# Layer 0's modulation split between TensorE and VectorE, and two first tiles run chunk by chunk

**Trace summary.** One profiled execution on the slowest core, in us unless ns is written; L12 is line 12 of the kernel. 1 busy time (PEld: TensorE's weight loads), 2 busy tenths in 40 slices (PEclk: granted clock), 3 DMA queues, 4 the chain that ended last, 5 costly groups with the idle time before them and its releaser, 6 DMA issues.

```text
span 1774.1 us, 22142 instructions; the slowest of 8 cores (1759.5 to 1774.1 us)
## 1 busy us (share of the span) xinstructions
PE 1694.8 (96%) x8681; PEld 1417.9 (80%) x8681; DVE 868.0 (49%) x1300; ACT 550.2 (31%) x843; POOL 539.6 (30%) x471
## 2 busy tenths in 40 slices
PE   6799999999999998898999999999999999889997
PEld 1688888888788887888888888888888888678885
DVE  0655553665423333778622224656532223469982
ACT  1333322111233111223322223343311112268872
POOL 0433331111012122323234443333321111148863
PEclk9899999999999999989999999999999999989999
DMA  8454556666466656978464554666563445756631
GB/s 270 149 174 158 170 162 208 217 214 220 138 197 190 178 167 197 256 228 248 154 211 166 166 166 147 186 193 199 180 179 119 119 119 158 216 191 238 226 127 48
DMA packets 174935, 321.43 MB, mean 181 GB/s; under 512 B 13168, under 2 KB 95216, under 8 KB 173808
## 3 DMA queue, kind: packets, MB, share of 16 engines
q1 hardware_dynamic: 174256, 317.92, 57.4%
q0 software_dynamic: 576, 2.10, 0.4%
HBM read 214.59 MB, written 105.38 MB: 180 GB/s over the span
## 4 chain that ended last, share of the span: by engine, by line
PE 80%; DMA 8%; DVE 5%; ACT 3%; issue 2%; SPq 1%; POOL 1%; DVEq 0%; ACTq 0%; POOLq 0%
PE ps L1405 63%; DMA vg_in<-vg 3%; PE ps L2029 2%; DMA x_in_s<-x 2%; PE ps L2042 2%; PE ps L2030 2%; PE ps L2001 2%; PE ps L1380 2%; PE ps L578 1%; PE ps L1770 1%; ACT prob L2108 1%; PE ps L817 1%; DMA qT_lo<-yT_lo 1%; PE ps L1782 1%; PE ps L1784 1%
## 5 line engine op out<-in xcount | busy, mean ns | idle before, releaser
L1405 PE MATMUL ps<-whi,a_hi 128*128 128x512 f32 x1824 | 571.9, 395 | 9.6 <-DVE a_lo L1261 6.3
L1405 PE MATMUL ps<-wlo,a_hi 128*128 128x512 f32 x1824 | 563.5, 390 | 0.0
L1405 PE MATMUL ps<-whi,a_lo 128*128 128x512 f32 x1824 | 562.7, 390 | 0.0
L1405 PEld LDWEIGHTS ps<-wlo,a_hi 128*128 128x128 f32 x1824 | 343.3, 188 | 72.4
L1405 PEld LDWEIGHTS ps<-whi,a_lo 128*128 128x128 f32 x1824 | 343.2, 188 | 72.1
L1405 PEld LDWEIGHTS ps<-whi,a_hi 128*128 128x128 f32 x1824 | 337.2, 189 | 77.8 <-DVE a_lo L1261 5.8
L1161 ACT ACTIVATE a_hi<-a_raw 128x1024 fp32r<-128x1024 f32 x114 | 120.4, 1056 | 410.7 <-DVE a_raw L1254 225.6
L1050 POOL TENSOR_TENSOR wlo<-w_raw,whi 128x1024 fp32r<-128x1024 f32 x48 | 117.0, 2438 | 345.1 <-ACT whi L1057 345.1
L1261 DVE TENSOR_TENSOR a_lo<-a_raw,a_hi 128x1024 fp32r<-128x1024 f32 x114 | 166.3, 1459 | 89.7 <-ACT a_hi L1161 89.5
L1290 DVE COPY y_out<-ps 128x512 f32<-128x512 f32 (+1 forms) x54 | 46.9, 869 | 297.2 <-ACT y_out L1174 160.0
L1077 POOL TENSOR_TENSOR y_out<-t_cos,t_sin 128x1024 f32<-128x1024 f32 x38 | 94.9, 2499 | 217.4 <-DVE t_sin L1282 217.4
(11 more groups left out here) (183 smaller groups left out, 1857.1 us busy)
## 6 DMA issues: line engine op xcount, KB each, us to landing
a_raw<-hT SPq DMA_DIRECT2D x54, 512.0 KB, 6.2
x_in_s<-in_x_all SPq DMA_DIRECT2D x36, 512.0 KB, 5.3
hT<-a_raw SPq DMA_DIRECT2D x36, 512.0 KB, 3.4
k_st<-kT SPq DMA_DIRECT2D x16, 1152.0 KB, 10.4
w_raw<-in_od_w_in SPq DMA_DIRECT2D x32, 512.0 KB, 6.2
w_raw<-in_ev_w_in SPq DMA_DIRECT2D x20, 512.0 KB, 6.3
qk<-y_out SPq DMA_DIRECT2D x18, 512.0 KB, 4.7
vg<-y_out SPq DMA_DIRECT2D x18, 512.0 KB, 3.0
```

Source lines behind the costliest of these rows:

```text
L1405: mm = e.matmul(y_ps[j][:, b, :], a[:, k, :], w[:, k, b * HB:(b + 1) * HB], start=(k == 0 and a is a_hi[j] and w is hi), stop=(k == KC - 1 ...
```

**Timings so far.**

| | before |
|---|---|
| device time, median of 3 runs | 1789.23 us (1777.09 to 1800.69) |
| the profiled execution's own time | 1775.94 us |
| its span, slowest core (cores from 1759.5) | 1774.1 us |
| TensorE matmul busy | 1694.8 us (96%) |
| VectorE busy | 868.0 us (49%) |
| ScalarE busy | 550.2 us (31%) |
| GpSimd busy | 539.6 us (30%) |
| main matmuls' share of the chain that ended last (L1405) | 63% |
| DMA, mean over the span | 181 GB/s |

**Computes.**

```python
for l in range(DEPTH):                      # DEPTH = 2; l = 0 is the even layer
    mod = silu(c) @ ada_w[l] + ada_b[l]     # 1024 -> 3 x 1024
    shift, scale, gate = split(mod, 3)
    mod_c = silu(c_ctx) @ ada_w[l] + ada_b[l]
    shift_c, scale_c, gate_c = split(mod_c, 3)
    h  = rmsnorm(x,  norm_pre[l]) * (1 + scale)   + shift      # 2048 x 1024 latent rows
    hc = rmsnorm(xc, norm_pre[l]) * (1 + scale_c) + shift_c    # 256 x 1024 context rows
    y, yc = mixer(h, hc, ...)               # begins with h @ w_in, float32
    x = x + gate * rmsnorm(y, norm_post[l])
```

**Modification.**

- The shift half of layer 0's matrix still goes through TensorE, as two 128x512 products for each chunk instead of four. The scale half is stored transposed, and VectorE forms it: one multiply with a row sum for each 128 x 1024 block and each of the two conditionings (16 operations). The conditionings come in for this as two rows broadcast to 128 partitions.
- SyncE issues the blocks of the two halves in turn, with 4 buffers for each; the weights follow after them, the third row tile after the fourth weight chunk, and the constants for the decay and lambda last.
- Tiles 0 and 1 are turned during the setup. For each contraction chunk, both are modulated, split and multiplied before the next chunk is taken; the last two chunks go tile by tile.
- What is computed for decay and lambda moves from the setup to tile 4 of pass 0 (`dve_lam`, `act_lam`). The first tiles' rows lie in a buffer of their own (`ramp_raw`).

```diff
-ADA_SLOTS = 7
+ADA_SLOTS = 4
+RAMP = 2
+LAM_TILE = 4
...
-        ada = sb("ada", [P, ADA_SLOTS, 2 * D], at=setup_bufs)
+        ada = sb("ada", [P, ADA_SLOTS, D], at=setup_bufs)
+        adaT = sb("adaT", [P, ADA_SLOTS, D], at=setup_bufs)
+        cond_row = sb("cond_row", [P, 2, D], at=setup_bufs)
+        mod_prod = sb("mod_prod", [P, D], at=setup_bufs)
+        mod_rows = sb("mod_rows", [P, D], at=setup_bufs)
+        ramp_raw = sb("ramp_raw", [P, RAMP, KC, P], at=setup_bufs)
...
         def sp_setup(e):
 
-            e.dma_start(cond[:, :, :], A["cond"]).then_inc(s_const, 16)
-            e.dma_start(ident[:, :], A["ident"]).then_inc(s_const, 16)
-            e.dma_start(npre[:, :, :], A["npre"]).then_inc(s_const, 16)
-            e.dma_start(adab[:, :, :], A["adab_cols"]).then_inc(s_const, 16)
-            sp_load(e, 0, 0, 0, 0, True)
+            e.dma_start(cond[:, :, :], A["cond"]).then_inc(s_c_in, 16)
+            for st in range(2):
+                e.dma_start(cond_row[:, st, :], row_broadcast(A["cond_rows"][st])).then_inc(s_c_in, 16)
             for k in range(KC):
+                slot = k % ADA_SLOTS
                 if k >= ADA_SLOTS:
-                    e.wait_ge(s_ada_used, k - ADA_SLOTS + 1)
-                e.dma_start(ada[:, k % ADA_SLOTS, :], A["ada_w0"][k * P:(k + 1) * P, :])\
-                    .then_inc(s_ada[k % ADA_SLOTS], 16)
-                if k == 0:
-                    e.dma_start(own_rows[:, :], A["own_rows"]).then_inc(s_more, 16)
-                    e.dma_start(lam_in[:, :, :], row_broadcast(A["diff_lambda"][0])).then_inc(s_more, 16)
-                    e.dma_start(log_e[:, :, :], row_broadcast(A["ret_decay_logit"][0])).then_inc(s_more, 16)
-                    e.dma_start(dec_cols[:, :], A["dec_cols"]).then_inc(s_more, 16)
-                    e.dma_start(subln[:, 0, :], row_broadcast(A["diff_subln"][0])).then_inc(s_more, 16)
-                    e.dma_start(npost[:, :, :], A["npost_cols"]).then_inc(s_more, 16)
-            sp_load(e, 0, 1, 0, 1, True)
-            for k in range(KC):
-                if k == KC - 1:
+                    e.wait_ge(s_sc_used, 2 * (k - ADA_SLOTS + 1))
+                e.dma_start(adaT[:, slot, :], A["ada_scaleT"][k]).then_inc(s_sc_in[slot], 16)
+                if k >= ADA_SLOTS:
+                    e.wait_ge(s_shift, k - ADA_SLOTS + 1)
+                e.dma_start(ada[:, slot, :], A["ada_shift"][k]).then_inc(s_sh_in[slot], 16)
+                if k == 1:
+                    e.dma_start(ident[:, :], A["ident"]).then_inc(s_const, 16)
+                    e.dma_start(npre[:, :, :], A["npre"]).then_inc(s_const, 16)
+                    e.dma_start(adab[:, :, :], A["adab_cols"]).then_inc(s_const, 16)
+                if k in (2, 3):
+                    sp_load(e, 0, k - 2, 0, k - 2, True)
+            for c in range(KC):
+                if c == KC - 1:
                     e.wait_ge(*weights_done(0, 0))
-                e.dma_start(w_first[k], weight_chunk(0, k)).then_inc(s_w_first[k], 16)
+                e.dma_start(w_first[c], weight_chunk(0, c)).then_inc(s_w_first[c], 16)
+                if c == 3:
+                    sp_load(e, 0, 2, 1, 0, False)
+            e.dma_start(own_rows[:, :], A["own_rows"]).then_inc(s_more, 16)
...
+            e.wait_ge(s_c_in, 48)
             e.activation(cond_silu[:, :, :], cond[:, :, :], ACT.Silu).then_inc(s_sete, 1)
-            act_square(e, 0, 0, 0)
-            act_norm(e, 0, 0, 0)
-            e.wait_ge(s_set, 9)
+            for st in range(2):
+                e.activation(cond_row[:, st, :], cond_row[:, st, :], ACT.Silu).then_inc(s_sete, 1)
+            for t in range(RAMP):
+                act_square(e, 0, 0, t)
+                act_norm(e, 0, t, t)
+            e.wait_ge(s_shift, KC)
+            e.activation(mod_rows[0:2, :], mod_ps, ACT.Copy).then_inc(s_sete, 1)
+            for c in range(KC):
+                e.wait_ge(s_w_first[c], 16)
+                e.activation(whi[0][:, c, :], w_first[c], ACT.Copy).then_inc(s_w_hi, 1)
+                for t in range(RAMP):
+                    e.wait_ge(s_r_raw, RAMP * c + t + 1)
+                    e.activation(a_hi[t][:, c, :], ramp_raw[:, t, c, :], ACT.Copy).then_inc(s_r_hi, 1)
+                if c == 5:
+                    act_square(e, 0, 1, 0)
+            act_norm(e, 0, 2, 0)
+
...
+        def pe_ramp_xT(e, t):
+
+            e.wait_ge(s_xn, t + 1)
+            for c in range(KC):
+                last = e.transpose(ramp_xT(t, c), x_n[:, c * P:(c + 1) * P], ident[:, :])
+            last.then_inc(s_xT, 1)
+
+        def ramp_xT(t, c):
+
+            return tp_ps[t].rearrange("p b (k n) -> p (b k) n", n=P)[:, c, :]
+
+        def pe_ramp_mm(e, t, c):
+
+            e.wait_ge(s_r_lo, RAMP * c + t + 1)
+            e.wait_ge(*weights_done(0, c))
+            for a, w in ((a_hi[t], whi[0]), (a_hi[t], wlo[0]), (a_lo[t], whi[0])):
+                for b in range(2):
+                    mm = e.matmul(y_ps[t][:, b, :], a[:, c, :], w[:, c, b * HB:(b + 1) * HB],
+                                  start=(c == 0 and a is a_hi[t] and w is whi[0]),
+                                  stop=(c == KC - 1 and a is a_lo[t]))
+            if c == KC - 1:
+                mm.then_inc(s_mm, 1)
 
         def pe_setup(e):
 
             e.wait_ge(s_sete, 1)
             for k in range(KC):
-                if k == KC // 2:
-                    pe_xT(e, 0, 0)
-                e.wait_ge(s_ada[k % ADA_SLOTS], 16 * (k // ADA_SLOTS + 1))
-                for b in range(4):
+                e.wait_ge(s_sh_in[k % ADA_SLOTS], 16 * (k // ADA_SLOTS + 1))
+                for b in range(2):
                     mm = e.matmul(ps[0:2, b, :], cond_silu[:, k, :], ada[:, k % ADA_SLOTS, b * HB:(b + 1) * HB],
                                   start=(k == 0), stop=(k == KC - 1))
-                mm.then_inc(s_ada_used, 1)
-            e.wait_ge(s_mod_rows, 2)
-            for b in range(2 * KC):
-                t = e.transpose(mod_cols[:, b, :], mod_rows[:, b * P:(b + 1) * P], ident[0:2, 0:2])
-            t.then_inc(s_mod_cols, 1)
-
-        def dve_setup(e):
-
-            n = 0
+                mm.then_inc(s_shift, 1)
+                if k == KC - 2:
+                    e.wait_ge(s_const, 16 * N_FIRST)
+                    pe_ramp_xT(e, 0)
+            pe_ramp_xT(e, 1)
+            e.wait_ge(s_sete, 4)
+            for k in range(KC):
+                t = e.transpose(mod_cols[:, k, :], mod_rows[0:2, k * P:(k + 1) * P], ident[0:2, 0:2])
+            t.then_inc(s_shift, 1)
+            for c in range(KC - 2):
+                for t in range(RAMP):
+                    pe_ramp_mm(e, t, c)
+            for t in range(RAMP):
+                for c in (KC - 2, KC - 1):
+                    pe_ramp_mm(e, t, c)
+                if t == 0:
+                    pe_xT(e, 0, RAMP)
+
...
+            for k in range(KC):
+                e.wait_ge(s_sc_in[k % ADA_SLOTS], 16 * (k // ADA_SLOTS + 1))
+                for st in range(2):
+                    e.wait_ge(s_sete, st + 2)
+                    ge(e, s_sc_used, 2 * k + st)
+                    e.scalar_tensor_tensor(out=mod_prod[:, :], in0=adaT[:, k % ADA_SLOTS, :], scalar=1.0,
+                                           in1=cond_row[:, st, :], op0=ALU.mult, op1=ALU.mult,
+                                           accum_out=ada_cols[:, 0, 1, k, st:st + 1]).then_inc(s_sc_used, 1)
+            e.wait_ge(s_const, 16 * N_FIRST)
+            e.wait_ge(s_sc_used, 2 * KC)
+            step(e.tensor_tensor(scale[:, 0], ada_cols[:, 0, 1],
+                                 adab[:, 0, KC:2 * KC].unsqueeze(2).to_broadcast([P, KC, 2]), ALU.add))
+            step(e.scalar_tensor_tensor(out=scale[:, 0], in0=scale[:, 0], scalar=1.0,
+                                        in1=npre[:, 0].unsqueeze(2).to_broadcast([P, KC, 2]),
+                                        op0=ALU.add, op1=ALU.mult))
+            e.wait_ge(s_shift, KC + 1)
+            step(e.tensor_tensor(shift[:, 0], mod_cols, adab[:, 0, 0:KC].unsqueeze(2).to_broadcast([P, KC, 2]), ALU.add))
+            for c in range(KC):
+                for t in range(RAMP):
+                    e.wait_ge(s_xT, t + 1)
+                    e.tensor_scalar(ramp_raw[:, t, c, :], ramp_xT(t, c), scale[:, 0, c, 0:1], shift[:, 0, c, 0:1],
+                                    ALU.mult, ALU.add).then_inc(s_r_raw, 1)
+                if c == KC - 1:
+                    e.wait_ge(s_r_raw, RAMP * KC)
+                    e.sem_inc(s_mo, RAMP)
+                if c % 2 == 0:
+                    first_lo(e, c)
+                for t in range(RAMP):
+                    e.wait_ge(s_r_hi, RAMP * c + t + 1)
+                    e.tensor_tensor(a_lo[t][:, c, :], ramp_raw[:, t, c, :], a_hi[t][:, c, :], ALU.subtract)\
+                        .then_inc(s_r_lo, 1)
+            e.sem_inc(s_hi, RAMP)
+            e.wait_ge(s_r_lo, RAMP * KC)
+            e.sem_inc(s_split, RAMP)
+
...
-                dve_mo(e, 0, 0, 0, 0, 0)
```

(140 more changed lines are left out.)

7 lines of the change are left out of this document (removed).

**Outcome.** New time over old: 1.016, so slower.

| | before | changed |
|---|---|---|
| device time, median (lowest to highest) of 5 runs each | 1795.55 us (1777.09 to 1800.69) | 1837.09 us (1808.9 to 2002.4) |
| ratio to before, 95% interval | | 1.016 (1.0089 to 1.0231) |
| profiled execution's own time | 1775.94 us | 1822.69 us |
| its span, slowest core (fastest core) | 1774.1 us (1759.5) | 1820.7 us (1785.1) |
| granted clock of the cores, mean over the span | 0.983 to 0.987 | 0.957 to 0.968 |

The ratio leaves out, for both kernels, executions in which one die ran at a lower clock than the other and took longer, which is why it is smaller than that of the medians. The changed kernel is slower by about 1.6%, some 28 us. In a second set of runs the ratio was 1.0163 (1.0098 to 1.0227).

The account below looks back on a forecast made before the run. TensorE's modulation products bound the setup, then transfers would; 9 us gained, less some 4 at tile 2 and perhaps 1 at tile 5, left 4. From 1789.2 that gave 1785, taken as 1782 us given the run spread, between 1768 and 1797.

Parts of the forecast that it names:

- a gain of 4 us: Whole span: 9 us earlier after two tiles, less some 4 us at tile 2 and perhaps 1 us at tile 5.
- The modulation's last product ends near 39 us and the first main matmul starts near 45 us.: Setup: transfers become the bound, last product 4.5 us earlier; chunkwise start brings the first main matmul 10 us earlier.
- Two tiles end near 74 us, with 4 us of low clock.: Tiles 0 and 1: 21.8 us at full clock, plus 4 for low clock and 3 for VectorE, ending 9 us earlier.
- Tile 2 gives back 4 us, as its low part stands behind tile 0's rotation.: Tile 2: its low part queues behind tile 0's rotation on VectorE, losing some 4 us.
- the forecast had 5: Lead after tile 2: two tiles end 9 us earlier, then tile 2 gives back some 4 us.
- The moved decay and lambda work costs perhaps 1 us at tile 5.: Tile 5: the decay and lambda work moved out of the setup loses perhaps 1 us.
- The rest of the span is untouched.: After the first 83 us and the small loss at tile 5: no change in time.
- the chunkwise start, where stalls would have given 1795 us: Setup: hand-offs between VectorE, ScalarE and GpSimd stall TensorE, keeping its clock low, 10 us more than allowed; no separate chance.

**Why the prediction was wrong.**

The prediction added up a gain of 4 us and put the time at 1782 us, between 1768 and 1797; measured were 1837 us and a ratio of 1.016 (1.0089 to 1.0231), which is a loss of some 28 us. That is within the 2 per cent to which it gave a chance of 0.97, but beyond its range and on the other side.

The main cause: the decay and lambda work, moved from the setup to tile 4, stops TensorE for 7.2 us at tile 5, and after that stop TensorE runs at a granted clock of 0.81 until pass 0 ends, at 290 us. With that work handed over in three pieces, so that TensorE does not stop, and all else of the change kept, the ratio to the kernel before was 0.9965 (0.9916 to 1.0014) in place of 1.0163 in the same set of runs: 35 us. The low clock is the larger part of it. From the first tile turned after the stop (tile 6) to the last tile of the pass (tile 17), 22.3 us are lost against the kernel before, with TensorE busy throughout: 3.5 us in the first step, and 18.8 us in ten steps of 13.66 us in place of 11.77.

Step by step:

- *The modulation's last product ends near 39 us and the first main matmul starts near 45 us.* 40.4 us and 44.7 us were measured; TensorE's modulation work is no longer the bound, and the 16 products on VectorE took 19.6 us at 1.23 us each, under the transfers, where 20.5 us were forecast.
- *Two tiles end near 74 us, with 4 us of low clock.* Core 2 ended them near 69 us; its clock was low only from 46 to 50 us. This part was too pessimistic by some 5 us.
- *Tile 2 gives back 4 us, as its low part stands behind tile 0's rotation.* Right: TensorE waited 3.5 us for that low part. At this point core 2 of the changed kernel was 8.4 us ahead (TensorE transposed the rows of tile 3 from 77.4 us, before from 85.8), where the forecast had 5.
- *The moved decay and lambda work costs perhaps 1 us at tile 5.* This is the step that failed. The prediction gave no reason for this 1 us and named no wait. The work is a chain that crosses between VectorE and ScalarE, on two engines that take their work in order. ScalarE had the normalised rows of tile 6 behind it, and TensorE needed these after two chunks of tile 5. The chain took 6.2 us, 112.5 to 118.7 us, and TensorE waited 7.2 us.
- *The rest of the span is untouched.* It was not: the rest of pass 0 after the stop, 11 more tiles, ran at 0.81. The prediction knew a low clock only as a few microseconds after an idle stretch, and it looked for a loss by it only in the chunkwise start, where stalls would have given 1795 us. That a stop and a low clock could decide was right in kind; the place and the size were wrong.

Moving the work alone into the kernel before (no chunkwise start) cost 17 us on cores 0 to 3 (1799.0 against 1781.6 us), and the granted clock after its stop read 0.50, near 1 and 0.81 in the same order. Moving it in the changed kernel from tile 4 to tile 12 moved TensorE's restart after the stop by 98 us (119.9 to 217.9) and the start of the low stretch by 102 us (128 to 230). So the stop at the moved work sets off the low stretch that follows it, with or without the new start.

Three things stay open. What sets the length: in these two runs it was some 15 us, in both profiled runs of the changed kernel 160 us, up to the last tile of pass 0. What a stop needs to bring it: in the kernel before, a stop of 5.7 us in the setup was followed by 0.50 and then 1.00, and no 0.81. And the share of the chunkwise start: in each profile of the changed kernel two of the eight cores read 0.81 from 51 to 53 us on, before the stop. In the run with the work at tile 12, cores 0 to 3 read 0.81 for some 14 us twice before 104 us. In the first profile core 0, one of the two, turned tile 17 7.9 us later than core 2, and it was the slowest core; before the change the two were 0.2 us apart there.

**What to carry to other kernels.**

Before small work is moved off a setup, follow its chain of hand-offs, and ask of each engine on it what stands behind it in order and when TensorE needs that; here a chain of operations of mostly 0.2 us took 6.2 us and stopped TensorE for 7.2. Hand such work over across tiles, so that each engine finds its operands ready. And where all cores multiply densely, a stop of TensorE can cost several times its own length: look at the granted clock for a hundred microseconds after it, not only at the restart.

**What the runs showed of the hardware.**

**A third clock level after a stop.** After TensorE's stops of 7.2 us the granted clock was 0.50 (1.2 GHz) for some 5 us from the restart, then nearly 1.00 (2.4 GHz) for 3 to 4 us in the changed kernel and 8 us with the work in the kernel before or at tile 12, then 0.81, between the two levels, while TensorE stayed fully busy. The same matmuls took 10.90 us for 48 at 1.00 and 12.61 us at 0.81. The Trainium skill, "TensorE: Matmul & The Clock Gate", Part 1 on the clock gate, names a peak-current limiter that takes a whole die to 13/16 of the clock once three of its cores run dense matmuls, and holds it while the load lasts. The level agrees with the 0.81 here. The rest agrees only in part: in the kernel before, eight cores multiplied densely from 80 to 400 us at 1.00, and in the changed one 0.81 ended at 290 us under full load; in its first profile cores 0 and 1 read 0.81 from 80 to 112 us while cores 2 and 3 of the same die read 1.00. That current is what is limited was not tried here.

**The low stretch differed tenfold in length after stops of the same length.** It was some 15 us with the work in the kernel before or at tile 12, which ran in one set, and 160 us in the changed kernel, in two other sets. The kernels and the sets both differ, so the runs do not tell which of them decides. It costs about 0.14 us for each us (1 - 11.77/13.66). With its stop it cost 13.8 us at tile 12 (1790.9 against 1777.1 us for the form in three pieces, cores 0 to 3) and 35 us at tile 4.

**VectorE's operations with two SBUF operands waited for GpSimd's.** In the chain at tile 5, the timeline of VectorE and then of GpSimd, core 2 of the changed kernel (start, us, engine, line, operation):

```profile
112.45 0.22 DVE L700 TENSOR_TENSOR lam_prod<-lam_in 128x64 f32<-128x64 f32 x1
112.70 0.22 DVE L701 TENSOR_REDUCE lam_sum<-lam_prod 128x1 f32<-128x64 f32 x1
112.96 2.15 DVE L700 TENSOR_TENSOR lam_prod<-lam_in 128x64 f32<-128x64 f32 x1
115.14 0.22 DVE L701 TENSOR_REDUCE lam_sum<-lam_prod 128x1 f32<-128x64 f32 x1
115.70 1.64 DVE L703 TENSOR_TENSOR neg_lam<-lam_exp 128x1 f32<-128x1 f32 x1 [0.34 <-ACT log_g L586]
```

```profile
112.68 2.34 POOL L1164 TENSOR_TENSOR y_out<-t_cos,t_sin 128x1024 f32<-128x1024 f32 x1 [5.09 <-DVE t_sin L1374]
114.98 2.34 POOL L1137 TENSOR_TENSOR wlo<-w_raw,whi 128x1024 fp32r<-128x1024 f32 x1
```

The first product, ahead of GpSimd's addition, took 0.22 us; the second, of the same shape, 2.15 us, and it ended when the addition ended (115.11 and 115.02 us). The subtraction of one column ended with GpSimd's next operation (117.34 and 117.32 us). The reductions with one operand took 0.22 us beside a busy GpSimd. Together that is 3.4 us of the 6.2 us chain, so that by these rows the waiting made about half of TensorE's stop; no run took it away. The Trainium skill, "GPSIMD Engine Reference", section 1 (Specifications), says that GpSimd's SBUF interfaces are shared with VectorE and contend with its instructions that read two SBUF inputs; these rows agree.
